# Low parts of gathered rows and of a pair's output: from a VectorE subtraction to a TensorE product with minus the identity and a ScalarE copy

## The chip, the cores and the metric

One core of a Trainium2 chip. The metric is the device time of one execution in microseconds; lower is better. The work on the core is done by TensorE (matrix products, with its weight loads), VectorE, ScalarE and GpSimd; SyncE issues most of the loads. Each engine runs its own instructions in a fixed order and waits for the others only on semaphores.

## The reference

One decoder layer on 256 tokens of width 1024: a mixing sub-layer (short convolution, Conformer convolution and cross-attention behind one input projection, gated and merged) and then a hierarchical mixture of experts, with which this case deals. For each token the router chooses one of 4 groups and in it 2 of 8 experts, each a SwiGLU MLP with 512 inner channels:

```
for e in range(N_EXPERTS):          # 32
    gate, up = jnp.split(z @ w_gate_up[e], 2, axis=-1)
    y = y + combine[..., e:e + 1] * ((jax.nn.silu(gate) * up) @ w_down[e])
return rms_norm(x + y, final_norm_g)
```

All of it is float32.

## The kernel before

**Two parts of every number.** TensorE works on float32r, which keeps fewer bits of the mantissa than float32. To keep precision, a value is split in a high part (a copy to float32r) and a low part (the value minus its high part), and the products that matter are summed. Weights come from HBM as float32 in units of 2 MB of two halves, 128 x 2048 each. For every half ScalarE makes the high part (`make_hi`, `expert_hi`, line 579) and VectorE the low part (`make_lo`, `expert_lo`, line 933). Four buffers of each are in use in the expert part (three of `hi`/`lo`, and `hi_last`/`lo_last`), so the high part of half N waits until TensorE has used half N-4 (`half_used`).

**The expert part** takes the 32 experts as 16 pairs (expert e and e+16), one pair in one `step`. A token belongs to at most one slot of either expert; a pair takes up to 64 slots per expert, and 16 pairs take one round for these inputs. `step(0, 0)` and `step(0, 1)` stand ahead of a loop with two steps per turn, seven turns. A pair has 12 halves: 8 of gate and up weights and 4 of down weights. The code of a step counts its halves from 0 to 11 for TensorE; ScalarE and VectorE run ahead, so their step goes from half 2 to half 13, of which 12 and 13 are halves 0 and 1 of the next pair. Only in the first step is it otherwise (up to half 9, and no down weights).

TensorE, in the order of `step` (line numbers of the products in brackets):
- `gate_or_up` halves 0 and 1 [1325], 8 products of 128x512 for each half;
- `combine` [1349], in the step of pair i for pair i-2: 8 products that add `put` times that pair's output (high and low part) into PSUM banks 0 to 3, which hold the residual sum. It waits for `y_lo_made`;
- halves 2 and 3;
- `gather(i + 1)` [1313]: 48 bf16 products of 128x128 that pick the next pair's rows into banks 6 and 7 (`DN`);
- halves 4 and 5; then the small slot products [1387, 1391], whose end is signalled as `slotted`;
- halves 6 and 7, the transposition of the gate half (`fold2`) [1401];
- `down` halves 8 and 9 [1339], which use h of pair i-1, into `DN` again, after `xeT_made`;
- the transposition of the up half [1411], `down` halves 10 and 11.

ScalarE: high parts of halves 2 to 5, the gate copy `gu_sb` [638], halves 6 and 7, the high part of the gathered rows `xeT` [485], half 8, `put` [648] (it waits for `comb_slot_made`), halves 9 and 10, the up copy [655], half 11, silu [661], halves 12 and 13, the high part of `hT` [617] (it waits for h), the high part of the output of pair i-1, `y_hi` [612].

VectorE: low parts of halves 2 to 7, the low part of the gathered rows (`xeT_lo`, line 998), `slot_weights` [1056, 1059] (it waits for `slotted`; its end is `comb_slot_made`), halves 8 and 9, `make_pick` [1006, 1008], halves 10 to 12, h [1091] (it waits for `silu_made` and `up_folded`; the profile calls the tile `silu_sb`), half 13, the low part of `hT` [1049], the two low parts of the output (`y_out_lo`, line 1063), which read `DN`.

Every order is written out by hand. SyncE issues a unit's load when the two low parts of the unit that held the slot before are made (`lo_made`); six slots are in use.

After the loop TensorE does the last `combine` but one, four `down` halves of the last pair and the last `combine`; then the final norm and the stores follow.

Of the kernel before, what the change touches and what calls it, by code (L numbers as in the profile page):

```python
# [22 lines left out]
P = 128  # L23
# [69 lines left out]
def hybrid_moe_kernel(nc, x, mem, w_dense, w_experts, w_route, cols, rows, consts, out):  # L93
    ctx = ExitStack()
    with ctx:
# [53 lines left out]

        part = at("part", S0, [2, T])  # L150
# [60 lines left out]
        silu_made, h_made, h_hi, h_lo = map(sem, ("silu_made", "h_made", "h_hi", "h_lo"))  # L211
        y_hi_made, y_lo_made, combined = map(sem, ("y_hi_made", "y_lo_made", "combined"))
# [175 lines left out]
        def _(act):  # L388
# [217 lines left out]
            nc.scalar.activation(ident_bf[:, :], ident, ACT.Copy).then_inc(ident_made, 1)  # L606
            expert_xeT(0, 0)

# [10 lines left out]
            def step(j, r):  # L619
# [11 lines left out]
                if start:  # L631
                    more(4, 5)
                else:
                    more(2, 3, 4, 5)
# [13 lines left out]
                nc.scalar.activation(put[:, r, :], G0[:, T:2 * T], ACT.Copy).then_inc(put_made, 1)  # L648
                more(9)
# [23 lines left out]
            with act.Fori(1, last_turn + 1) as j:  # L673
                step(j, 0)
                step(j, 1)
            expert_hi(last_turn, 2 * STEP - 4, 2)
# [17 lines left out]
        def _(dve):  # L694
# [371 lines left out]
            def step(j, r):  # L1066
                first = isinstance(j, int)
                i = 2 * j + r
                start = first and i == 0
                at_half = 0 if start else STEP * r - 4  # L1070

                def more(*halves):
                    for k in halves:
                        expert_lo(j, at_half, k)

                if start:
                    more(4, 5, 6, 7)
                else:
                    more(2, 3, 4, 5, 6, 7)
                xeT_lo(i + 1, (r + 1) % 2)  # L1080
                slot_weights(i, r)
                more(8, 9)
                make_pick(r, slice(r + 2, r + 3) if first else bass.ds(2 * j + (r + 2), 1))
                if not start:
                    more(10, 11, 12)
                dve.wait_ge(silu_made, i + 1)
                dve.wait_ge(up_folded, i + 1)
                if not start:
                    dve.wait_ge(h_lo, i)
                up = G1[:, 0:4 * SLOTS].rearrange("p (f o s) -> p f o s", o=1, s=SLOTS).to_broadcast([P, 4, 2, SLOTS])  # L1090
                nc.vector.tensor_tensor(h_sb[:, :, :, :], silu_sb[:, :, :, :], up, ALU.mult).then_inc(h_made, 1)  # L1091
                if not start:
                    more(13)
                hT_lo(i)
                if not start:
                    dve.wait_ge(y_hi_made, i)
                    for g in range(2):
                        y_out_lo(g, DN[g], y_lo_made)
# [25 lines left out]
        def _(pe):  # L1124
# [179 lines left out]
            def gather(i, par):  # L1304

                pe.wait_ge(pick_made, 2 * TT * i + TT)
                for c in range(KT):
                    dst = ps[:, 6 + c // 4, c % 4 * 2 * SLOTS:(c % 4 + 1) * 2 * SLOTS]
                    for k in range(3 * TT):
                        part_, t = k // TT, k % TT  # L1310
                        if isinstance(i, int) and i == 0 and c == 0:
# [3 lines left out]
                                  start=(k == 0), stop=(k == 3 * TT - 1))  # L1315
# [36 lines left out]

            seed(2)
# [3 lines left out]
            def step(j, r, q):  # L1357
# [9 lines left out]
                if not first:  # L1367
                    pe.wait_ge(put_made, i - 1)
                    pe.wait_ge(y_lo_made, 2 * i - 2)
                    combine(r)  # L1370
                gate_or_up(j, at_half, 2, r)
                gate_or_up(j, at_half, 3, r)
# [6 lines left out]
                gate_or_up(j, at_half, 5, r)  # L1379

# [43 lines left out]

            pe.wait_ge(put_made, 2 * last_turn + 1)
            pe.wait_ge(y_lo_made, 4 * last_turn + 2)
            combine(0)
            pe.wait_ge(silu_made, 2 * last_turn + 2)
            pe.wait_ge(h_made, 2 * last_turn + 2)
            pe.wait_ge(h_lo, 2 * last_turn + 2)  # L1430
            for k in range(4):
                down(last_turn, 2 * STEP - 4, k, k // 2, (G0, G1))
# [57 lines left out]
```

## Time and profile before

| | us |
|---|---|
| runs (median of 3) | 932.5 (930.64 to 933.02) |
| the profiled execution, its own time | 932.25 |
| its span | 930.4 |
| PE (TensorE products) busy | 873.7, 94% |
| PEld (weight loads) busy | 747.8, 80% |
| DVE (VectorE) busy | 820.6, 88% |
| ACT (ScalarE) busy | 621.9, 67% |
| POOL (GpSimd) busy | 10.8, 1% |
| loads and stores | 270.64 MB, mean 291 GB/s |

The expert part lasts from about 403 us to the end. Busy time counts an instruction from its start to its end in the record. Records of neighbours overlap: a VectorE remainder has 2.29 us in the record, while the next one starts 2.20 us after it; a full product has 0.39 us, while the next starts 0.23 us after it. The time that an instruction takes from its engine is therefore read as its pitch, the distance to the start of the next one.

### The profile page before, as it was taken

The numbers are of one execution on the slowest core, as the hardware profiler recorded it, in microseconds if no ns is written. First come the engines' busy times: TensorE is split into PE (matmuls) and PEld (weight loads), VectorE is DVE, ScalarE is ACT, GpSimd is POOL, SyncE is SP. The second block draws the span as 40 slices with busy tenths as digits, with TensorE's granted clock in tenths as the row PEclk, the third lists the DMA queues.
The fourth block names the chain that finished last, engine by engine and source line by source line (L and its number), as shares of the span: only waits on it lengthen the run. The fifth ranks groups of instructions, "written<-read, shape, count | busy, mean of one in ns | idle before, by whom it ended". The sixth has DMA issues, their size and how long they took to land.

```text
span 930.4 us, 14506 instructions
## 1 busy us (share of the span) xinstructions
PE 873.7 (94%) x5670; PEld 747.8 (80%) x5670; DVE 820.6 (88%) x872; ACT 621.9 (67%) x537; POOL 10.8 (1%) x19
## 2 busy tenths in 40 slices
PE   5999999999999899788999999999999999999975
PEld 5999999999899899567777777777777777777764
DVE  5368999999967867688999999999999999999993
ACT  6563434345454664657887888887888788887882
POOL 0110000000000000020000000000000000000000
PEclk9999999999999999989999999999999999999997
DMA  9853645455342496438999999999999999999921
GB/s 378 373 182 117 230 140 210 153 192 201 122 175 91 182 367 253 172 104 320 384 384 398 408 399 399 385 416 392 400 396 410 396 394 394 406 399 397 397 75 46
DMA packets 20147, 270.64 MB, mean 291 GB/s; under 512 B 2192, under 2 KB 2448, under 8 KB 3856
## 3 DMA queue, kind: packets, MB, share of 16 engines
q1 hardware_dynamic: 19696, 268.59, 73.3%
q10 hardware_dynamic: 416, 1.57, 0.5%
q8 instruction: 24, 0.39, 0.2%
q14 instruction: 11, 0.09, 0.0%
HBM read 269.10 MB, written 1.05 MB: 290 GB/s over the span
## 4 chain that ended last, share of the span: by engine, by line
PE 40%; DVE 31%; issue 18%; ACT 8%; DVEq 1%; DMA 1%; ACTq 0%; SPq 0%
DVE lo L933 10%; PE ps L1154 9%; PE ps L1156 9%; PE ps L1155 9%; DVE lo_last L933 8%; ACT hi L579 7%; PE ps L1325 5%; DVE lo L705 2%; DVE conv L792 2%; PE ps L1169 1%; PE ps L1171 1%; PE ps L1170 1%; DVE y_lo L1063 1%; DVE hT L1049 1%; DVE silu_sb L1091 1%
## 5 line engine op out<-in xcount | busy, mean ns | idle before, releaser
L933 DVE TENSOR_TENSOR lo<-raw,hi 128x2048 fp32r<-128x2048 f32 x142 | 323.6, 2289 | 8.7 <-ACT hi L579 7.8
L579 ACT ACTIVATE hi<-raw 128x2048 fp32r<-128x2048 f32 x141 | 264.3, 1909 | 3.5 <-PE ps L1325 3.5
L1325 PE MATMUL ps<-hi,xeT 128*128 128x512 f32 x384 | 159.1, 414 | 15.7 <-DVE lo L933 11.7
L705 DVE TENSOR_TENSOR lo<-raw,hi 128x2048 fp32r<-128x2048 f32 x62 | 141.8, 2289 | 28.1 <-ACT hi L397 26.7
L1154 PE MATMUL ps<-inA,hi 128*128 128x256 f32 x576 | 164.3, 285 | 1.6 <-DVE lo L705 1.1
L397 ACT ACTIVATE hi<-raw 128x2048 fp32r<-128x2048 f32 x63 | 120.7, 1915 | 63.4 <-PE ps L1156 41.0
L1155 PE MATMUL ps<-inA,hi 128*128 128x256 f32 x576 | 163.0, 283 | 0.0
L1156 PE MATMUL ps<-inA,lo 128*128 128x256 f32 x576 | 163.0, 283 | 0.0
L1325 PE MATMUL ps<-lo,xeT 128*128 128x512 f32 x384 | 151.4, 394 | 0.0
L1154 PEld LDWEIGHTS ps<-inA,hi 128*128 128x128 f32 x576 | 110.6, 192 | 2.6 <-DVE lo L705 2.5
L1325 PEld LDWEIGHTS ps<-hi,xeT 128*128 128x128 f32 x384 | 72.6, 189 | 48.4 <-DVE lo L933 31.8
L1155 PEld LDWEIGHTS ps<-inA,hi 128*128 128x128 f32 x576 | 110.6, 192 | 0.1
L1156 PEld LDWEIGHTS ps<-inA,lo 128*128 128x128 f32 x576 | 110.5, 192 | 0.0
L933 DVE TENSOR_TENSOR lo_last<-raw,hi_last 128x2048 fp32r<-128x2048 f32 x48 | 109.8, 2287 | 0.0
L792 DVE SCALAR_TENSOR_TENSOR conv<-u_sb,col,conv 128x255 f32<-128x255 f32 (+29 forms) x240 | 94.2, 467 | 0.0
L579 ACT ACTIVATE hi_last<-raw 128x2048 fp32r<-128x2048 f32 x48 | 91.6, 1909 | 0.0
L1325 PEld LDWEIGHTS ps<-lo,xeT 128*128 128x128 f32 x384 | 72.8, 190 | 13.4
L1154 PE MATMUL ps<-inB,hi 128*128 128x256 f32 x256 | 72.7, 284 | 0.9 <-DVE lo L705 0.9
L1155 PE MATMUL ps<-inB,hi 128*128 128x256 f32 x256 | 72.4, 283 | 0.0
L1156 PE MATMUL ps<-inB,lo 128*128 128x256 f32 x256 | 72.4, 283 | 0.0
L1339 PE MATMUL ps<-hi,hT 128*128 128x512 f32 x192 | 65.0, 420 | 0.9
L1339 PE MATMUL ps<-lo,hT 128*128 128x512 f32 x192 | 60.1, 394 | 0.0
(215 smaller groups left out, 1228.4 us busy)
## 6 DMA issues: line engine op xcount, KB each, us to landing
raw<-in_w_experts SPq DMA_DIRECT2D x96, 2048.0 KB, 9.8
raw<-in_w_dense SPq DMA_DIRECT2D x29, 2048.0 KB, 7.7
raw<-in_w_dense SPq DMA_DIRECT2D x2, 1024.0 KB, 8.2
x_sb<-in_x SPq DMA_DIRECT2D x1, 1024.0 KB, 4.9
mem_sb<-in_mem SPq DMA_DIRECT2D x1, 1024.0 KB, 15.5
x_again<-in_x ACTq DMA_DIRECT2D x1, 1024.0 KB, 5.0
out<-x SPq DMA_DIRECT2D x2, 512.0 KB, 2.7
ffn_row<-in_rows ACTq DMA_DIRECT2D x1, 512.0 KB, 7.3
```

The source lines that it names most:

```text
L397: return nc.scalar.activation(conv_half(hi, N), raw_half(slot, h), ACT.Copy)
L579: nc.scalar.activation(expert_half(hi, N0), raw_flat(slot, k % 2), ACT.Copy).then_inc(hi_made, 1)
L705: nc.vector.tensor_tensor(conv_half(lo, N), raw_half(slot, h), conv_half(hi, N).bitcast(f32), ALU.subtract).then_inc(lo_made, 1)
L792: nc.vector.scalar_tensor_tensor(conv[:, c, shift:T], u_sb[:, c, 0:T - shift], w, conv[:, c, shift:T], ALU.mult, ALU.add).then_inc(conv_st ...
L933: nc.vector.tensor_tensor(expert_half(lo, N0), raw_flat(expert_slot(m), k % 2), expert_half(hi, N0).bitcast(f32), ALU.subtract).then_inc(l ...
L1049: nc.vector.tensor_tensor(hT[:, :, :, SLOTS:2 * SLOTS], h_sb[:, :, :, :], hT[:, :, :, 0:SLOTS].bitcast(f32), ALU.subtract).then_inc(h_lo, 1)
L1063: nc.vector.tensor_tensor(y_lo[g][:, :], bank, y_hi[:, g * 512:(g + 1) * 512].bitcast(f32), ALU.subtract).then_inc(done, 1)
L1154: mm(dst, w_hi[:, k, c * P:(c + 1) * P], acts[:, 0, k, :], start=(k == 0), stop=False)
L1155: mm(dst, w_hi[:, k, c * P:(c + 1) * P], acts[:, 1, k, :], start=False, stop=False)
L1156: last = mm(dst, w_lo[:, k, c * P:(c + 1) * P], acts[:, 0, k, :], start=False, stop=(k == KT - 1))
L1325: last = mm(dst, xeT[:, par, 4 * (k % 2) + kt, k // 2 % 2, :], expert_half(w, N)[:, kt * 512:(kt + 1) * 512], start=(k % 4 == 0 and kt == ...
L1339: last = mm(DN[g], hT[:, 2 * h + kt, x, :], expert_half(w, N)[:, a:a + 512], start=(x == 0 and h == 0 and kt == 0 and w is hi), stop=(x == ...
```

## The change

VectorE gives up two kinds of low parts in every pair. Instead TensorE adds minus the high part, a product of the high part with `minus_ident`, onto the PSUM banks that still hold the full value, and ScalarE copies the rest to float32r.

- Gathered rows: `xeT_remainder`, two products of 512 columns, stands behind half 5 and ahead of the slot products on TensorE; `expert_xeT_lo`, one copy of 128x1024, stands behind `put` and ahead of half 9 on ScalarE. VectorE's `xeT_lo` stays only for the first pair.
- Output of a pair: `y_remainder`, two products, stands behind half 1 on TensorE; `y_out_lo`, two copies of 128x512, stands between halves 4 and 5 on ScalarE. VectorE's stays only for the last pair.
- `combine` moves from between halves 1 and 2 to behind half 3, ahead of `gather`; after the loop it moves from ahead of the four `down` halves to between the second and the third.
- `gather` sets the start flag once for each bank instead of once for each of the four column groups in it.
- `minus_ident` is made once, by a ScalarE copy of 128x128.

```diff
--- before.py
+++ after.py
@@ -146,6 +146,8 @@
         put = at("put", A0 + 12 * KB, [2, T], r32)
         ident_bf = at("ident_bf", S0 + 2 * KB, [P], bf16)
         fold2 = at("fold2", S0 + 2 * KB + 512, [2, SLOTS])
+
+        minus_ident = at("minus_ident", S0 + 4 * KB, [P], r32)
 
         part = at("part", S0, [2, T])
         square_out = at("square_out", S0, [512])
@@ -209,6 +211,7 @@
         gate_out, up_out, slotted, comb_slot_made = map(sem, ("gate_out", "up_out", "slotted", "comb_slot_made"))
         fold2_made, gate_folded, up_folded = map(sem, ("fold2_made", "gate_folded", "up_folded"))
         silu_made, h_made, h_hi, h_lo = map(sem, ("silu_made", "h_made", "h_hi", "h_lo"))
+        xeT_rest, y_rest = sem("xeT_rest"), sem("y_rest")
         y_hi_made, y_lo_made, combined = map(sem, ("y_hi_made", "y_lo_made", "combined"))
         sumsq3, out_made, stored = map(sem, ("sumsq3", "out_made", "stored"))
         last_hi, last_lo = sem("last_hi"), sem("last_lo")
@@ -604,7 +607,19 @@
             act.wait_ge(x2_made, 4)
             expert_hi(0, 0, 3)
             nc.scalar.activation(ident_bf[:, :], ident, ACT.Copy).then_inc(ident_made, 1)
+            nc.scalar.activation(minus_ident[:, :], ident, ACT.Copy, scale=-1.0).then_inc(ident_made, 1)
             expert_xeT(0, 0)
+
+            def expert_xeT_lo(i, par):
+
+                act.wait_ge(xeT_rest, i)
+                nc.scalar.activation(xeT[:, par, :, :, SLOTS:2 * SLOTS], gathered_view(), ACT.Copy).then_inc(xeT_made, 1)
+
+            def y_out_lo(count):
+
+                act.wait_ge(y_rest, count)
+                for g in range(2):
+                    nc.scalar.activation(y_lo[g][:, :], DN[g], ACT.Copy).then_inc(y_lo_made, 1)
 
             def y_out(i, used):
 
@@ -631,7 +646,10 @@
                 if start:
                     more(4, 5)
                 else:
-                    more(2, 3, 4, 5)
+                    more(2, 3, 4)
+                    if not isinstance(j, int):
+                        y_out_lo(i - 1)
+                    more(5)
                 act.wait_ge(half_used, used + 4)
                 if not start:
                     act.wait_ge(gate_folded, i)
@@ -646,6 +664,7 @@
                 act.wait_ge(comb_slot_made, i + 1)
                 act.wait_ge(slotted, i + 1)
                 nc.scalar.activation(put[:, r, :], G0[:, T:2 * T], ACT.Copy).then_inc(put_made, 1)
+                expert_xeT_lo(i + 1, (r + 1) % 2)
                 more(9)
                 if not start:
                     more(10)
@@ -673,6 +692,7 @@
             with act.Fori(1, last_turn + 1) as j:
                 step(j, 0)
                 step(j, 1)
+            y_out_lo(2 * last_turn + 1)
             expert_hi(last_turn, 2 * STEP - 4, 2)
             expert_hi(last_turn, 2 * STEP - 4, 3)
             act.wait_ge(half_used, 2 * STEP * last_turn + (DENSE + 2 * STEP))
@@ -1077,7 +1097,6 @@
                     more(4, 5, 6, 7)
                 else:
                     more(2, 3, 4, 5, 6, 7)
-                xeT_lo(i + 1, (r + 1) % 2)
                 slot_weights(i, r)
                 more(8, 9)
                 make_pick(r, slice(r + 2, r + 3) if first else bass.ds(2 * j + (r + 2), 1))
@@ -1092,10 +1111,6 @@
                 if not start:
                     more(13)
                 hT_lo(i)
-                if not start:
-                    dve.wait_ge(y_hi_made, i)
-                    for g in range(2):
-                        y_out_lo(g, DN[g], y_lo_made)
 
             step(0, 0)
             step(0, 1)
@@ -1312,7 +1327,7 @@
                             pe.wait_ge((z_part0, z_part1, z_part2)[part_], t + 1)
                         last = mm(dst, z_parts[:, part_, t, c * P:(c + 1) * P],
                                   pick2[:, par, t, :, :].rearrange("p x s -> p (x s)"),
-                                  start=(k == 0), stop=(k == 3 * TT - 1))
+                                  start=(k == 0 and c % 4 == 0), stop=(k == 3 * TT - 1), skip_group_check=True)
                 last.then_inc(gathered, 1)
 
             def gate_or_up(j, at_half, k, par):
@@ -1350,6 +1365,23 @@
                                       start=False, stop=False, skip_group_check=True)
                     last.then_inc(combined, 1)
 
+            def y_remainder(count):
+
+                pe.wait_ge(y_hi_made, count)
+                for g in range(2):
+                    last = mm(DN[g], minus_ident[:, :], y_hi[:, g * 512:(g + 1) * 512], start=False, stop=True,
+                              skip_group_check=True)
+                last.then_inc(y_rest, 1)
+
+            def xeT_remainder(i, par):
+
+                pe.wait_ge(xeT_hi, i + 1)
+                for a in range(2):
+                    last = mm(DN[a], minus_ident[:, :],
+                              xeT[:, par, 4 * a:4 * a + 4, :, 0:SLOTS].rearrange("p c x s -> p (c x) s"),
+                              start=False, stop=True, skip_group_check=True)
+                last.then_inc(xeT_rest, 1)
+
             seed(2)
             gather(0, 0)
             seed(3)
@@ -1365,11 +1397,13 @@
                 gate_or_up(j, at_half, 0, r)
                 gate_or_up(j, at_half, 1, r)
                 if not first:
+                    y_remainder(i - 1)
+                gate_or_up(j, at_half, 2, r)
+                gate_or_up(j, at_half, 3, r)
+                if not first:
                     pe.wait_ge(put_made, i - 1)
                     pe.wait_ge(y_lo_made, 2 * i - 2)
                     combine(r)
-                gate_or_up(j, at_half, 2, r)
-                gate_or_up(j, at_half, 3, r)
                 gather(i + 1, (r + 1) % 2)
                 if not start:
                     pe.wait_ge(h_made, i)
@@ -1377,6 +1411,9 @@
                     pe.wait_ge(loops_made, 1)
                 gate_or_up(j, at_half, 4, r)
                 gate_or_up(j, at_half, 5, r)
+                if start:
+                    pe.wait_ge(ident_made, 2)
+                xeT_remainder(i + 1, (r + 1) % 2)
 
                 pe.wait_ge(gate_out, i + 1)
                 pe.wait_ge(pick_made, 2 * TT * (i + 1))
@@ -1422,14 +1459,17 @@
                 step(j, 0, bass.ds(j % TURNS * 2, 1))
                 step(j, 1, bass.ds(j % TURNS * 2 + 1, 1))
 
+            y_remainder(2 * last_turn + 1)
+            pe.wait_ge(silu_made, 2 * last_turn + 2)
+            pe.wait_ge(h_made, 2 * last_turn + 2)
+            pe.wait_ge(h_lo, 2 * last_turn + 2)
+            down(last_turn, 2 * STEP - 4, 0, 0, (G0, G1))
+            down(last_turn, 2 * STEP - 4, 1, 0, (G0, G1))
             pe.wait_ge(put_made, 2 * last_turn + 1)
             pe.wait_ge(y_lo_made, 4 * last_turn + 2)
             combine(0)
-            pe.wait_ge(silu_made, 2 * last_turn + 2)
-            pe.wait_ge(h_made, 2 * last_turn + 2)
-            pe.wait_ge(h_lo, 2 * last_turn + 2)
-            for k in range(4):
-                down(last_turn, 2 * STEP - 4, k, k // 2, (G0, G1))
+            down(last_turn, 2 * STEP - 4, 2, 1, (G0, G1))
+            down(last_turn, 2 * STEP - 4, 3, 1, (G0, G1))
             pe.wait_ge(put_made, 2 * last_turn + 2)
             pe.wait_ge(last_lo, 2)
             combine(1)
```

## Rows read from the trace of the kernel before

**Rows 1.** Windows: from:to, length, PE PEld DVE ACT POOL busy (x), clock, DMA share, GB/s.
```profile
340.00:350.00 10.00, 10.00 (x86) 10.00 (x85) 6.91 (x9) 3.19 (x4) 0.00 (x0) 1.00 1.01 431
...
500.00:850.00 350.00, 338.65 (x1909) 260.67 (x1908) 346.37 (x256) 288.91 (x210) 0.00 (x0) 1.00 0.99 399
...
908.00:910.00 2.00, 2.00 (x6) 1.58 (x5) 2.00 (x2) 0.00 (x0) 0.00 (x0) 0.50 0.03 8
```

**Rows 2.** Waits from 500 to 850 us: us in total, times, longest.
```profile
ACT put L648 <- DVE comb_slot L1059: 15.9, 11, 1.4
...
DVE lo L933 <- ACT hi L579: 3.0, 11, 0.3
```

**Rows 3.** Timeline of VectorE, one pair: start, length, line, operation.
```profile
636.12 1.22 DVE L998 TENSOR_TENSOR xeT<-ps,xeT 128x1024 fp32r<-128x1024 f32 x1
637.26 0.28 DVE L1056 TENSOR_TENSOR fold<-cst,ps 128x128 f32<-128x128 f32 x1
...
637.52 4.64 DVE L933 TENSOR_TENSOR lo<-raw,hi 128x2048 fp32r<-128x2048 f32 x2
642.08 0.49 DVE L1006 TENSOR_TENSOR pick<-cst,rank_tab 128x128 bf16<-128x128 f32 x2
...
642.87 2.29 DVE L933 TENSOR_TENSOR lo<-raw,hi 128x2048 fp32r<-128x2048 f32 x1
...
649.48 0.68 DVE L1091 TENSOR_TENSOR silu_sb<-silu_sb,ps 128x512 f32<-128x512 f32 x1
...
652.28 0.69 DVE L1049 TENSOR_TENSOR hT<-silu_sb,hT 128x512 fp32r<-128x512 f32 x1
652.88 1.29 DVE L1063 TENSOR_TENSOR y_lo<-ps,y_hi 128x512 fp32r<-128x512 f32 x2
654.08 2.29 DVE L933 TENSOR_TENSOR lo<-raw,hi 128x2048 fp32r<-128x2048 f32 x1
656.28 2.29 DVE L933 TENSOR_TENSOR lo_last<-raw,hi_last 128x2048 fp32r<-128x2048 f32 x1
...
901.73 0.68 DVE L1091 TENSOR_TENSOR silu_sb<-silu_sb,ps 128x512 f32<-128x512 f32 x1
```

**Rows 4.** Timeline of ScalarE, the same pair.
```profile
637.64 0.39 ACT L648 ACTIVATE put<-ps 128x256 fp32r<-128x256 f32 x1 [1.44 <-DVE comb_slot L1059]
637.92 3.72 ACT L579 ACTIVATE hi<-raw 128x2048 fp32r<-128x2048 f32 x2
...
650.26 0.64 ACT L617 ACTIVATE hT<-silu_sb 128x512 fp32r<-128x512 f32 x1 [2.15 <-DVE silu_sb L1091]
650.79 1.01 ACT L612 ACTIVATE y_hi<-ps 128x1024 fp32r<-128x1024 f32 x1
651.70 1.90 ACT L579 ACTIVATE hi<-raw 128x2048 fp32r<-128x2048 f32 x1
```

**Rows 5.** Timeline of TensorE's products, the same pair.
```profile
627.14 0.50 PE L1325 MATMUL ps<-hi_last,xeT 128*128 128x512 f32 x1
...
629.09 2.85 PE L1313 MATMUL ps<-pick,z_parts 128*128 128x128 bf16 x48
631.75 0.47 PE L1325 MATMUL ps<-hi,xeT 128*128 128x512 f32 x1
...
635.57 0.27 PE L1391 MATMUL ps<-ident_bf,pick 128*128 128x128 bf16 x2
...
654.40 0.39 PE L1349 MATMUL ps<-y_hi,put 128*128 128x512 f32 x1
...
656.01 0.39 PE L1349 MATMUL ps<-y_lo,put 128*128 128x512 f32 x1
656.42 0.50 PE L1325 MATMUL ps<-hi,xeT 128*128 128x512 f32 x1
```

**Rows 6.** Timeline of TensorE's products at the end.
```profile
906.47 0.80 PE L1349 MATMUL ps<-y_hi,put 128*128 128x512 f32 x1 [4.69 <-DVE y_lo L1063]
```

## The prediction

> **What bounds the kernel now.** I read the busy time by stretches first. Over the 350 us in the middle of the expert part VectorE is busy 346.37 us, TensorE 338.65 and ScalarE 288.91, with the DMA engines at a share of 0.99 and 399 GB/s [rows 1]. Two things look full there, VectorE and the DMA. The waits of the same stretch tell them apart: VectorE waits 3.0 us in all, for ScalarE's high parts, ScalarE waits 15.9 us at the copy of `put` for VectorE's slot weights, and no wait for a DMA of expert weights is among them [rows 2]. Earlier, while TensorE still worked on dense weights, the DMA moved 431 GB/s [rows 1], so 399 is the pace at which slots come free.
>
> The order of one pair's work is in the timelines of the three engines [rows 3 to 5]. VectorE does twelve remainders of weight halves at a pitch of 2.20 us (654.08 to 656.28), the remainder of the gathered rows (pitch 1.14), two of the pair's output (pitch 1.20 together), the two small products of `slot_weights`, the picks, h and its remainder. A pair takes (901.73 - 649.48) / 8 = 31.53 us from one h to the next [rows 3]. So VectorE is the bound, with no dependency loop longer than its own work.
>
> **What the change takes from VectorE.** 1.14 + 1.20 = 2.34 us a pair. By that alone a pair would take 29.2 us.
>
> **What it adds.** TensorE gets four products of 512 columns, at the pitch of `combine`'s, (656.01 - 654.40) / 7 = 0.23 us [rows 5], together 0.92. The row stream of `xeT` comes in runs of 64 elements, which no product of this shape here has; bounds are nothing beyond 0.46 for the two, and twice that; I take 0.46, as every full product here has that pitch. ScalarE gets one copy of two banks at 0.91 (`y_hi`, 650.79 to 651.70, has the shape) and two of one bank, some 1.0 together [rows 4]. Its `minus_ident` copy runs once, in a time when it is idle: nothing. The changed start flags of `gather` cost nothing.
>
> **What it moves.** This decides. `combine`, 8 x 0.23 = 1.84 us, ran between halves 1 and 2, where TensorE waited for VectorE anyway (0.41 us is left of that wait at 656.42, behind it [rows 5]). Now it stands behind half 3, ahead of `gather`, and the `xeT` remainder stands ahead of the slot products. VectorE's `slot_weights` waits for these. Behind `slot_weights`, ScalarE does `put`, the new copy of the low rows, and only then the high part of half 9. And once h is made, ScalarE does the high part of hT, `y_hi` and then the high part of half 2, while VectorE no longer has `y_lo` to fill that time. Each is a true dependency or the fixed order of one engine, so they close into one loop, once round for each pair. From the end of the remainder of half 3:
>
> - TensorE starts 0.05 later (656.37 to 656.42); half 3 takes 1.95 (627.14 to 629.09); `combine` 1.84; `gather` 2.66 (629.09 to 631.75); halves 4 and 5 and the slot products 4.09 (631.75 to 635.84); the remainder 0.46 [rows 3, 5]: 11.05.
> - Handed to VectorE, 0.05; from its first small product to `put` 0.38 (637.26 to 637.64); `put` 0.28; the low rows 0.91; the high part of half 9 1.90 + 0.05 [rows 3, 4]: 14.62.
> - VectorE: half 9 2.20; picks 0.79; halves 10 to 12 6.61 (642.87 to 649.48) [rows 3]: 24.22. h begins.
> - h to ScalarE 0.78 (649.48 to 650.26); hT and `y_hi` 1.44; half 2's high part 1.90 + 0.05 [rows 3, 4]: 28.39.
> - VectorE: half 2 2.20, half 3 to its end 2.29 [rows 3]: **32.88 us**.
>
> No pair can be shorter than this loop: 1.35 us more than 31.53. The same in VectorE's terms: it waits for the slot products (four remainders after half 3 it is through at about 9.1, they come at 11.1: 2.0), for half 9 (through with half 8 at 13.56, goes on at 14.62: 1.06) and for half 2 (through at 27.6, goes on at 28.39: 0.77). That is 3.8 us of new waiting for 2.34 saved.
>
> I looked for a wait later than the ones in the loop. Low output: ScalarE copies it behind the high part of half 4 and is through about when the remainder of half 3 ends, some 1.9 us before `combine` asks; nothing. Half 5's high part, now 1.0 later, comes 0.2 ahead of VectorE, half 6's 0.3 behind it; both vanish in the 2.0 that VectorE waits next. The low rows are ready 2.6 us before the products of half 8 ask. TensorE's own work is 108 products of 0.23, `gather` 2.66 and some 2 us of small products, 29.6 us; its waits in the new order are about 0.9 and 1.1 us. SyncE's loads need 2,097,152 x 6 bytes in 32.88 us, 383 GB/s: less than now.
>
> **The sum.** Pairs 0 and 1 have no `combine` and lose part of VectorE's work: an estimate of -0.5 us. From half 3 of pair 2 to half 3 of pair 15 are 13 loops: 13 x 1.35 = +17.5. From there to the last h the loop takes 24.22, before 22.44 (658.57 to 649.48 + 31.53): +1.8. At the end, TensorE waited 4.69 us for `y_lo` and began `combine` at 906.47, 4.74 after h [rows 6]. Now it goes on with half 0 when the low part of hT is there, 0.60 + 2.20 + 0.69 = 3.5 after h, a gain of 1.2. Before, the granted clock was 0.50 there (908 to 910 [rows 1]), the lower of its levels, 1.2 GHz, after that long idle spell; it may fall for a shorter time, the spells being shorter. Between 1.2 and 3.9 I take 1.8, nearer the first, as TensorE still idles over 2 us. Sum: -0.5 + 17.5 + 1.8 - 1.8 = +17.0. The profiled execution took 932.25 us (span 930.4), near the median of 932.5; so 949.3 for such an execution, and **949.5** as a median.
>
> **Rivals.**
> *VectorE's saving comes through.* If my reading of the orders were wrong at one of the three waits, the bound would be TensorE's 29.6 us plus its starts after waits, about 30.0: 15 pairs x 1.5 = 22 us, 910. For it speaks that VectorE is busy 99% [rows 1]; against it, that it must wait for products issued after `combine`. The slot products would have to come over 2 us sooner. Chance 0.06. The Trainium skill, Perfetto Trace Analysis, Identifying the Most-Contended Engine, says that the engine with the highest occupancy is to be optimized first. It would by itself expect a gain here. The occupancy of this trace agrees with its premise; whether its advice pays, this trace doesn't show.
>
> *The DMA is the bound and hides all.* Its share of 0.99 to 1.00 [rows 1] says so; then nothing changes: 932.5. Against it stand 431 GB/s at 340 us and the waits [rows 1, 2]. It would need a pair time that stays at 31.53, below my loop. Chance 0.03. The Trainium skill, DMA: Bandwidth & Descriptors, Where 436 GB/s comes from, names about 358 GB/s a core as what binds loads from HBM, though it also measures more for a core alone. By 358 a pair would take some 35 us, an estimate; this trace's 399 and 431 GB/s speak against it.
>
> *The clock falls each pair.* TensorE's two waits of about 1 us could bring the lower level with them. At half rate for some 3 us it would lose 1.5 a pair: 949.5 + 14 x 1.5 = 970. A wait of 0.4 to 0.7 us brings none now (clock 1.00 from 500 to 850 [rows 1]). Chance 0.04.
>
> *The forecast,* the loop: 0.87.
>
> **Range and chances.** The terms leave room: the strided stream adds up to 0.46 x 13 = 6 us, handings of 0.05 could be 0.10 (four of them: 2.6 us), starts without a bubble take 0.1 off (1.3 us), pairs 0 and 1 and the end +-2. So the likeliest case spans 944 to 957; 943 to 958 leaves out the rivals, 0.13, and a little of the forecast's own. Over 0.3%, or 2.8 us, is about what a measurement of this kernel can tell from no change. Faster 0.06, same 0.03, slower 0.91.
>
> **What would show it.** In the profile after: one h to the next 32.9 us; VectorE idle about 2 us ahead of the fold product, released by TensorE's slot products, 1 us ahead of half 9 and 0.8 ahead of half 2, both released by ScalarE; ScalarE's idle ahead of `put` small change, its copies 0.9 and 2 x 0.5; DMA near 383 GB/s; clock 1.00. A pair time near 30 us would refute the loop, one near 31.5 would say that transfers or an equal loop hold it; a wait at the products of half 8 or at `combine` would mean that the copies, not the order, are late.

## The result, and where the time went

The changed kernel takes 949.64 us (median, 948.8 to 950.92) against 932.76 (930.64 to 933.13): a ratio of 1.0187, 95% interval 1.0167 to 1.0207. The profiled execution has a span of 948.1 us, before 930.4. The forecast was 949.5, with a range of 943 to 958.

The middle of the expert part, in the windows of the changed kernel (columns as in [rows 1]):

```profile
500.00:850.00 350.00, 330.74 (x1898) 260.63 (x1896) 308.52 (x214) 301.11 (x237) 0.00 (x0) 1.00 0.98 383
```

VectorE has 308.52 us of work in 350 where it had 346.37 [rows 1], and the DMA moves 383 GB/s, as the longer pair asks for. TensorE has 330.74 for 338.65, ScalarE 301.11 for 288.91, and the clock is at 1.00: no engine's own work fills the time. What they wait for stands in the waits of the same stretch (us in total, times, longest):

```profile
DVE fold L1076 <- PE ps L1428: 21.4, 11, 1.9
DVE lo L953 <- ACT hi L582: 20.1, 32, 1.0
...
ACT put L666 <- DVE comb_slot L1079: 10.3, 11, 0.9
```

VectorE waits 21.4 us for the slot products (L1428 is the second of them, L1391 before) and 20.1 for high parts; before, it waited 3.0 for high parts and had no wait for TensorE that the view lists [rows 2]. ScalarE's own wait at `put`, for VectorE, is 10.3 for 15.9. The timeline of VectorE for one pair, with its waits in brackets:

```profile
640.12 2.29 DVE L953 TENSOR_TENSOR lo_last<-raw,hi_last 128x2048 fp32r<-128x2048 f32 x1
644.36 0.29 DVE L1076 TENSOR_TENSOR fold<-cst,ps 128x128 f32<-128x128 f32 x1 [1.94 <-PE ps L1428]
...
644.63 2.28 DVE L953 TENSOR_TENSOR lo<-raw,hi 128x2048 fp32r<-128x2048 f32 x1
647.89 2.29 DVE L953 TENSOR_TENSOR lo<-raw,hi 128x2048 fp32r<-128x2048 f32 x1 [0.97 <-ACT hi L582]
...
657.50 0.69 DVE L1110 TENSOR_TENSOR silu_sb<-silu_sb,ps 128x512 f32<-128x512 f32 x1
...
661.65 2.29 DVE L953 TENSOR_TENSOR lo<-raw,hi 128x2048 fp32r<-128x2048 f32 x1 [0.67 <-ACT hi L582]
...
670.81 2.29 DVE L953 TENSOR_TENSOR lo<-raw,hi 128x2048 fp32r<-128x2048 f32 x1 [0.26 <-ACT hi L582]
```

The three waits of the forecast are there in their places: 1.94 us ahead of the first small product, released by TensorE's slot products, 0.97 ahead of half 9 and 0.67 ahead of half 2, both released by ScalarE; the 0.26 ahead of half 6 is spent in time that VectorE would wait for the slot products anyway. Then the reason for each, in the timeline of ScalarE:

```profile
644.75 0.39 ACT L666 ACTIVATE put<-ps 128x256 fp32r<-128x256 f32 x1 [0.93 <-DVE comb_slot L1079]
645.03 1.02 ACT L616 ACTIVATE xeT<-ps 128x1024 fp32r<-128x1024 f32 x1
645.94 3.71 ACT L582 ACTIVATE hi<-raw 128x2048 fp32r<-128x2048 f32 x2
...
658.82 1.01 ACT L627 ACTIVATE y_hi<-ps 128x1024 fp32r<-128x1024 f32 x1
659.73 1.90 ACT L582 ACTIVATE hi<-raw 128x2048 fp32r<-128x2048 f32 x1
```

and in the timeline of TensorE's products:

```profile
635.28 0.40 PE L1364 MATMUL ps<-y_hi,put 128*128 128x512 f32 x1
...
637.11 2.85 PE L1328 MATMUL ps<-pick,z_parts 128*128 128x128 bf16 x48
639.77 0.47 PE L1340 MATMUL ps<-hi,xeT 128*128 128x512 f32 x1
...
643.53 0.61 PE L1380 MATMUL ps<-xeT,minus_ident 128*128 128x512 f32 x2
...
644.05 0.27 PE L1428 MATMUL ps<-ident_bf,pick 128*128 128x128 bf16 x2
...
662.41 0.62 PE L1372 MATMUL ps<-y_hi,minus_ident 128*128 128x512 f32 x2
664.00 0.50 PE L1340 MATMUL ps<-hi,xeT 128*128 128x512 f32 x1 [0.96 <-DVE lo L953]
```

`combine` runs from 635.28 to 637.11 and `gather` only then; the remainder product takes 0.45 us (643.53 to 643.98) ahead of the slot products. On ScalarE the low rows take 0.91 (645.03 to 645.94) between `put` and half 9, and `y_hi` is followed by half 2, which VectorE has been waiting for since the low part of hT. From one h to the next, over the 13 pairs from 2 to 15, the changed kernel takes 32.88 us (493.04 to 920.49), the one before 31.53 (491.86 to 901.73).

### The profile page after: what moved, and what is told of

The parts are those of the page before. It is cut to its first block, busy times and chain, and to the rows that moved or that the text cites. A ratio compares the mean times of both kernels' runs of the same rounds, so it can differ in the third digit from the quotient of the medians.

```text
span 948.1 us, 14626 instructions
## 1 busy us (share of the span) xinstructions
PE 880.8 (93%) x5732; PEld 759.8 (80%) x5732; DVE 787.3 (83%) x826; ACT 654.7 (69%) x584; POOL 10.7 (1%) x19
## 3 DMA queue, kind: packets, MB, share of 16 engines
HBM read 269.10 MB, written 1.05 MB: 285 GB/s over the span
## 4 chain that ended last, share of the span: by engine, by line
PE 53%; DVE 23%; issue 12%; ACT 10%; DMA 1%; DVEq 1%; ACTq 0%; SPq 0%
PE ps L1340 10%; PE ps L1169 9%; PE ps L1171 9%; PE ps L1170 9%; DVE lo L953 7%; ACT hi L582 6%; DVE lo_last L953 6%; PE ps L1328 5%; PE ps L1364 3%; DVE lo L725 2%; ACT xeT L616 2%; DVE conv L812 2%; PE ps L1184 1%; PE ps L1186 1%; PE ps L1185 1%
```

## The experiments

Two theories stood against each other. *The loop*: each pair must go once round a chain of TensorE, VectorE and ScalarE, whose length is set by the order of the instructions. *The load*: the change costs what it adds to TensorE and ScalarE, and order hardly counts. The pair times below are read between the starts of h on VectorE. The diffs are shortened: `@@ act @@`, `@@ dve @@` and `@@ pe @@` name the engine whose program a line belongs to, `...` stands for lines left out, and only the lines for a pair in the middle are shown, not those for the first pair and for the end.

| kernel | forecast us, pair | measured us (ratio to before, 95%) | pair |
|---|---|---|---|
| rows_only | 932, 31.47 | 931.99 (0.9991, 0.9979 to 1.0002) | 31.48 |
| output_only | 931, 31.51 | 932.19 (0.9986, 0.9973 to 0.9999) | 31.52 |
| combine_moved_only | 938.5, 31.94 | 947.72 (1.0164, 1.015 to 1.0178) | 31.93 or 33.15 |
| filled | 938, 31.94 | 938.06 (1.0061, 1.0042 to 1.008) | 31.93 |
| combine_back | 932.5, 31.65 | 931.81 (0.9994, 0.998 to 1.0007) | 31.61 |
| copy_later | 937, 31.97 | 936.66 (1.0048, 1.0029 to 1.0068) | 31.97 |
| half2_early | 939, 32.1 | 937.34 (1.0067, 1.0044 to 1.0091) | 32.10 |
| slots_early | 940, 32.2 | 940.25 (1.0087, 1.0065 to 1.0108) | 32.19 |
| three | 909, 30.0 | 913.17 (0.9802, 0.9786 to 0.9819) | 30.45 |
| four | 904, 29.8 | 908.47 (0.9742, 0.9723 to 0.9761) | 30.16 |

**Each half of the change alone.** rows_only keeps TensorE's and ScalarE's part for the gathered rows, and has the output and the end of the kernel as before (against the changed kernel):

```diff
@@ act @@
-                        y_out_lo(i - 1)
@@ dve @@
                 hT_lo(i)
+                if not start:
+                    dve.wait_ge(y_hi_made, i)
+                    for g in range(2):
+                        y_out_lo(g, DN[g], y_lo_made)
@@ pe @@
                 gate_or_up(j, at_half, 1, r)
                 if not first:
-                    y_remainder(i - 1)
+                    pe.wait_ge(put_made, i - 1)
+                    pe.wait_ge(y_lo_made, 2 * i - 2)
+                    combine(r)
                 gate_or_up(j, at_half, 2, r)
                 gate_or_up(j, at_half, 3, r)
-                if not first:
-                    pe.wait_ge(put_made, i - 1)
-                    pe.wait_ge(y_lo_made, 2 * i - 2)
-                    combine(r)
```

> The gathered rows as in the changed kernel, the pair's output as in the one before (VectorE's y_lo, combine between halves 1 and 2). Loop theory: from the end of half 3's remainder TensorE needs 1.95 + 2.66 + 3.75 + 0.46 + 0.34, the slot products are there at 9.26, VectorE is through at 9.0; put 0.66, low rows 0.91, half 9's high part 1.95: half 9 goes on at 12.78, h at 22.38, then 0.6 + 2.2 + 0.6 + 1.2 of VectorE and 4.49 for halves 2 and 3: 31.47 us a pair against 31.53 before. So 1.14 us less work on VectorE brings nothing: 932 us, within 0.3% of before. Rival, the cost is the added work on TensorE and ScalarE: half of the 17 us stays, 941. Rival, each saving pays for itself: 1.14 x 15 = 17 us less, 916.

output_only is the other half: VectorE's `xeT_lo` back, ScalarE's copy and `xeT_remainder` out.

```diff
@@ act @@
-                expert_xeT_lo(i + 1, (r + 1) % 2)
@@ dve @@
+                xeT_lo(i + 1, (r + 1) % 2)
                 slot_weights(i, r)
@@ pe @@
-                xeT_remainder(i + 1, (r + 1) % 2)
```

> The pair's output as in the changed kernel (y_remainder, y_lo on ScalarE, combine behind half 3), the gathered rows as before. Loop theory: slot products at 10.64 after half 3's remainder, VectorE through at 10.15; put at 11.02, half 9 at 13.25, h at 22.85, ScalarE's hT, y_hi and half 2 take 4.17 more, halves 2 and 3 4.49: 31.51 us a pair against 31.53. With the shorter end, 931 us, within 0.3% of before. Rival, added work: 941. Rival, each saving pays: 1.20 x 15 = 18 us less, 915.

Both kernels differ from the one before by 0.14% at most, and the pair times are the forecast ones to 0.01 us. VectorE gave up 1.14 or 1.20 us a pair and the pair became no shorter. The timeline of VectorE in rows_only, its waits alone:

```profile
599.63 2.29 DVE L949 TENSOR_TENSOR lo<-raw,hi 128x2048 fp32r<-128x2048 f32 x1 [0.29 <-ACT hi L582]
...
607.71 2.29 DVE L949 TENSOR_TENSOR lo<-raw,hi 128x2048 fp32r<-128x2048 f32 x1 [0.97 <-ACT hi L582]
```

It waits 0.97 + 0.29 = 1.26 us a pair for high parts, before 0.27 (3.0 us in 11 pairs [rows 2]): most of the 1.14 it was spared. So either half alone costs nothing, and the two together cost 17 us. The terms of the forecast say why. The same loop in the kernel before is 30.10 us long: 0.05 + 1.95 + 2.66 + 4.09 + 0.05 to VectorE, 0.38 + 0.28 + 1.95 to half 9, 9.60 to h, 0.60 + 2.20 + 0.60 + 1.20 of VectorE and 4.49. It was 1.4 us shorter than a pair. The gathered rows add 0.46 + 0.91 to it, which makes 31.47; the output adds `combine`'s 1.84 and takes 0.43 of `y_lo` off, 31.51; both together make 32.88. In each half alone the loop already is what a pair takes, but that is no longer than the 31.53 of before; only together do they make it longer.

**`combine` alone.** The kernel before, with `combine` behind half 3:

```diff
                 gate_or_up(j, at_half, 1, r)
-                if not first:
-                    pe.wait_ge(put_made, i - 1)
-                    pe.wait_ge(y_lo_made, 2 * i - 2)
-                    combine(r)
                 gate_or_up(j, at_half, 2, r)
                 gate_or_up(j, at_half, 3, r)
+                if not first:
+                    pe.wait_ge(put_made, i - 1)
+                    pe.wait_ge(y_lo_made, 2 * i - 2)
+                    combine(r)
```

> The kernel before, with combine behind half 3 and nothing else. Loop theory: slot products at 10.64, VectorE through at 10.15, half 9 goes on at 13.25, h at 22.85, VectorE's own 0.6 + 2.2 + 0.6 + 1.2 and 4.49: 31.94 us a pair, 0.41 more than before, 14 times: 938.5 us. Rival, added work is the cost: nothing is added, 932.8.

The time, 947.7, is far above both. The pair times are of two kinds: 31.93, the loop's, for six of the fourteen from h of pair 1 to h of pair 15, and 33.15 for eight. The timeline of TensorE's products in this kernel, ahead of half 2:

```profile
628.36 0.39 PE L1325 MATMUL ps<-lo,xeT 128*128 128x512 f32 x1
630.64 0.50 PE L1325 MATMUL ps<-hi,xeT 128*128 128x512 f32 x1 [1.89 <-DVE lo L933]
```

and its windows behind two such waits (columns as in [rows 1], the clock third from the end):

```profile
664.00:666.00 2.00, 2.00 (x6) 1.56 (x5) 2.00 (x2) 1.15 (x1) 0.00 (x0) 0.50 1.01 426
630.00:634.00 4.00, 3.26 (x13) 2.40 (x14) 4.00 (x3) 3.23 (x2) 0.00 (x0) 1.00 0.98 418
```

After the wait that ended at 662.6 the granted clock was 0.50, 1.2 GHz; after the wait that ended at 630.6 it was 1.00. Where `combine` no longer stands, TensorE waits 1.86 to 1.89 us in every pair, and behind eight of the fourteen the clock fell: 2 us of work behind each of these show 0.50 to 0.61, and the pairs in which they lie are the eight of 33.15. To see whether the clock is the whole cause, `filled` puts products that add nothing into the wait:

```diff
+            nc.scalar.activation(zero[:, :], ident, ACT.Copy, scale=0.0).then_inc(ident_made, 1)
...
                 gate_or_up(j, at_half, 1, r)
+                if not first:
+                    pe.wait_ge(ident_made, 2)
+                    pe.wait_ge(y_hi_made, i - 1)
+                    for n in range(4):
+                        mm(G0, zero[:, :], y_hi[:, n % 2 * 512:(n % 2 + 1) * 512], start=False, stop=False,
+                           skip_group_check=True)
                 gate_or_up(j, at_half, 2, r)
```

> The run with combine moved only gave 31.93 us for some pairs, as the loop has it, and 33.15 for the others, where the granted clock was at 0.50 after TensorE's wait of 1.89 us ahead of half 2. This kernel adds, behind half 1, four products of a zero matrix with y_hi onto the gate bank: 0.92 us of TensorE's time inside that wait, nothing on the loop. If the clock is the cause of the long pairs, the wait falls to about 0.97, all pairs take 31.94 and the time is 938 us. If the long pairs have another cause (loads, an alternation of buffers), they stay, and it is 947 or more.

All pairs take 31.93, and the time falls by 9.7 us, for four more products a pair. The window over the middle of the expert part, with a mean clock of 0.97 where `combine` is moved only:

```profile
500.00:850.00 350.00, 324.50 (x1866) 263.07 (x1867) 335.62 (x248) 283.52 (x205) 0.00 (x0) 0.97 0.98 386
```

and the same window of `filled`, with 1.00:

```profile
500.00:850.00 350.00, 332.91 (x1935) 268.31 (x1933) 342.93 (x253) 288.70 (x210) 0.00 (x0) 1.00 0.99 394
```

**The order of the three engines.** combine_back has `combine` behind half 1 in the changed kernel, with `y_remainder` behind half 0 and ScalarE's `y_lo` behind half 2:

```diff
@@ act @@
-                    more(2, 3, 4)
+                    more(2)
                     if not isinstance(j, int):
                         y_out_lo(i - 1)
-                    more(5)
+                    more(3, 4, 5)
@@ pe @@
                 gate_or_up(j, at_half, 0, r)
+                if not first:
+                    y_remainder(i - 1)
                 gate_or_up(j, at_half, 1, r)
                 if not first:
-                    y_remainder(i - 1)
+                    pe.wait_ge(put_made, i - 1)
+                    pe.wait_ge(y_lo_made, 2 * i - 2)
+                    combine(r)
                 gate_or_up(j, at_half, 2, r)
                 gate_or_up(j, at_half, 3, r)
-                if not first:
-                    pe.wait_ge(put_made, i - 1)
-                    pe.wait_ge(y_lo_made, 2 * i - 2)
-                    combine(r)
```

> The changed kernel with combine between halves 1 and 2 again; y_remainder stands behind half 0, and ScalarE's y_lo behind the high part of half 2. Loop theory: combine's 1.84 us leave the loop, but ScalarE's y_lo now stands ahead of half 3's high part, which puts 0.6 of it back: 31.65 us a pair, 1.23 less than 32.88, 14 times: 932.5 us. Rival, added work is the cost: 949.6 as the changed kernel.

All of the added work is in this kernel, and it takes no longer than the one before. Then three reorderings, each alone, with the same work as the changed kernel. copy_later:

```diff
@@ act @@
-                expert_xeT_lo(i + 1, (r + 1) % 2)
                 more(9)
+                expert_xeT_lo(i + 1, (r + 1) % 2)
```

half2_early, where half 14 of a step is half 2 of the next one:

```diff
@@ act @@
-                    more(2, 3, 4)
+                    more(3, 4)
...
-                    more(12, 13)
+                    more(12, 13, 14)
```

slots_early, with the slot products and their waits as a function (here `slot_products()` also stands for the lines that are taken out):

```diff
@@ pe @@
                 gather(i + 1, (r + 1) % 2)
+                slot_products()
...
                 gate_or_up(j, at_half, 4, r)
                 gate_or_up(j, at_half, 5, r)
...
                 xeT_remainder(i + 1, (r + 1) % 2)
-                slot_products()
```

> The changed kernel with ScalarE's copy of the low rows behind the high part of half 9 instead of ahead of it. Loop theory: half 9 goes on at 13.71 instead of 14.62 after half 3's remainder: 31.97 us a pair, 0.91 less, 14 times: 937 us. VectorE's wait for half 9 falls from 0.97 to about 0.1. Rival, the amount of ScalarE's and TensorE's work is the cost, not its place: 949.6.

> The changed kernel with ScalarE's high part of the next pair's half 2 ahead of hT's high part, into the 2.15 us in which ScalarE waits for h. Loop theory: VectorE's wait of 0.67 to 0.77 for half 2 goes: 32.1 us a pair, 14 times 0.77: 939 us. Rival, place does not matter: 949.6.

> The changed kernel with TensorE's slot products right behind gather, ahead of halves 4 and 5. Loop theory: VectorE no longer waits 1.94 for them, but ScalarE's copy of the low rows still waits for the remainder product behind half 5, at 11.05, and half 9's high part stands behind it: half 9 goes on at 13.96 instead of 14.62. So of the 2 us only 0.66 is had: 32.2 us a pair, 940 us, and VectorE's wait moves to half 9. Rival, the loop is through the slot products alone: 1.94 less a pair, 922.

The first two give back the length of the link that they take out of the loop, 0.91 and 0.78 us a pair. The third is the telling one. It takes a wait of 1.94 us away and gains 0.69. The timeline of VectorE in slots_early, its waits alone:

```profile
607.55 2.29 DVE L953 TENSOR_TENSOR lo<-raw,hi 128x2048 fp32r<-128x2048 f32 x1 [1.33 <-ACT hi L582]
610.73 2.29 DVE L953 TENSOR_TENSOR lo<-raw,hi 128x2048 fp32r<-128x2048 f32 x1 [0.89 <-ACT hi L582]
...
624.49 2.29 DVE L953 TENSOR_TENSOR lo<-raw,hi 128x2048 fp32r<-128x2048 f32 x1 [0.67 <-ACT hi L582]
```

No wait for TensorE is left on VectorE. 1.33 us ahead of half 8 and 0.89 ahead of half 9 have come in its place, both for ScalarE: half 8's high part waits for the buffer of half 4, half 9's stands behind the copy of the low rows, which waits for the remainder product behind half 5. The wait ahead of half 8 was not in the forecast; it lies inside the time that half 9 would have taken anyway.

**All at once.** `three` has the three reorderings together, `four` also sets `combine` and, behind it, the slot products behind half 4:

> All three reorderings at once: slot products behind gather, the copy of the low rows behind half 9, half 2's high part ahead of hT's. Loop theory: none of VectorE's three waits is left, VectorE needs 28.75 us a pair, TensorE's own work 29.6 and some starts, so TensorE is the bound: about 30.0 us a pair, 909 us, below both kernels. If the DMA has its limit at the 431 GB/s seen, 29.2 us is its part, no wait. Rival, the added work is the cost: 949.6; rival, transfers hold the pair at 31.5: 931.

`four` against `three`:

```diff
-                    combine(r)
                 gather(i + 1, (r + 1) % 2)
-                    slot_products()
                 gate_or_up(j, at_half, 4, r)
+                    combine(r)
+                    slot_products()
                 gate_or_up(j, at_half, 5, r)
```

> The three reorderings, and combine behind half 4 with the slot products behind it. With three reorderings a pair takes 30.45 us; TensorE's products have 29.3 of it, and a loop is left through combine: half 3's remainder, half 3, combine, gather, half 4 (10.9 with ScalarE's high part of half 8, which waits for half 4's buffer), then VectorE from half 8 to the next half 3, 19.1: 30.0 and some starts. With combine out of it that loop is 28.2; TensorE's 29.3 and a few starts are the bound: 29.8 us a pair, 904 us. Rival: the DMA, which would have to give 422 GB/s, comes short (414 was its mean with three, 431 its highest before): 30.3 and 911.

Both are faster than both kernels: 19.6 and 24.5 us under the kernel before, 36 and 41 under the changed one, with its work unchanged. They need the change as well as the order: VectorE's own work in the kernel before is a pair of 31.53 us less 0.27 of waits, 31.3, so no reordering alone could bring a pair of 30.45 or 30.16. The reorderings were not tried on the kernel before. The window of the middle in `three`:

```profile
500.00:850.00 350.00, 346.47 (x2048) 283.01 (x2047) 331.12 (x233) 323.29 (x254) 0.00 (x0) 1.00 1.00 414
```

and in `four`:

```profile
500.00:850.00 350.00, 348.13 (x2050) 285.19 (x2048) 334.54 (x234) 326.70 (x255) 0.00 (x0) 1.00 1.00 417
```

TensorE is busy 348.13 us of 350 in `four`, where it was 330.74 in the changed kernel, and the DMA gives 417 GB/s, with no wait for a DMA in the list of waits of this stretch. Both stay above their forecasts, by 0.45 and 0.36 us a pair. In `three` the 1.33 us ahead of half 8 stayed, which the forecast had as gone: half 8's high part waits for the buffer of half 4, and `combine` stands ahead of half 4, which is why `four` moves it. That loop is the pair in `three`: 10.75 us from the end of half 3's remainder to half 8 on VectorE (618.52 to 629.27) and 19.71 from there to the end of the next half 3, 30.46 together. The expectation of `three` had no such loop, and that of `four` had it 0.5 short, at 10.9 + 19.1. The timeline of VectorE in `four`, its waits alone:

```profile
599.88 2.29 DVE L954 TENSOR_TENSOR lo<-raw,hi 128x2048 fp32r<-128x2048 f32 x1 [1.06 <-ACT hi L582]
...
622.04 2.29 DVE L954 TENSOR_TENSOR lo<-raw,hi 128x2048 fp32r<-128x2048 f32 x1 [0.26 <-ACT hi L582]
...
630.05 2.29 DVE L954 TENSOR_TENSOR lo<-raw,hi 128x2048 fp32r<-128x2048 f32 x1 [1.05 <-ACT hi L582]
```

and of ScalarE, the high part of half 9:

```profile
628.10 1.92 ACT L582 ACTIVATE hi<-raw 128x2048 fp32r<-128x2048 f32 x1 [0.88 <-PE ps L1341]
```

What is left is 1.05 us ahead of half 9, whose high part waits 0.88 us for TensorE to give the buffer of half 5 back. That is one more loop, through the four buffers of weight halves: half 3, `gather`, half 4, `combine`, the slot products and half 5 on TensorE, half 9's high part, then VectorE to the next half 3. By the forecast's terms it is 10.59 + 2.00 + 9.60 + 7.89 = 30.1 us. The expectation had worked the buffers out for half 8 only. In the trace this loop closes without a gap: the remainder of half 3 ends at 617.38, TensorE starts half 3 at 617.44 and has no wait that the timeline lists up to the end of half 5, half 9's high part starts at 628.10 and its remainder at 630.05, and from there VectorE doesn't wait until the next half 3 is done at 647.56, 30.18 us after the first. TensorE's own products, with some 29 us of the pair, are close behind; no run separates the two.

## Why the forecast was right

*The loop.* Forecast 32.88 us a pair, measured 32.88; against 31.53, 1.35 for each of 13 pairs, 17.6 us. Single terms: the remainder product 0.45 for 0.46, so the rows in runs of 64 elements cost nothing extra; low rows 0.91; ScalarE's two copies of `y_lo` 0.95 for 1.0. The waits came out at 1.94, 0.97, 0.67 and 0.26 for 2.0, 1.06, 0.77 and 0.3; they are differences of the loop to VectorE's own arrival, and only the loop sets the time.

*The rest of the sum.* Up to h of pair 2 the forecast gave -0.5 + 1.8 = +1.3, measured +1.18 (493.04 for 491.86). The end was to give back 1.8 and gave 1.1: from the last h to the end of the span 27.61 us for 28.67. This term was off in size, and the clock is the reason. The timeline of TensorE's products there:

```profile
922.86 0.73 PE L1372 MATMUL ps<-y_hi,minus_ident 128*128 128x512 f32 x2 [2.30 <-ACT y_hi L627]
924.21 1.21 PE L1354 MATMUL ps<-hi,hT 128*128 128x512 f32 x2 [0.62 <-DVE hT L1069]
...
937.21 0.47 PE L1364 MATMUL ps<-y_hi,put 128*128 128x512 f32 x1 [2.17 <-DVE y_lo L1083]
...
937.83 0.63 PE L1364 MATMUL ps<-y_hi,put 128*128 128x512 f32 x1
```

TensorE went on with half 0 at 924.21, 3.7 us after h for the forecast 3.5, a gain of 1.0 for 1.2. Two waits of 2.30 and 0.62 us, with only two products between them, also brought the lower clock; its eight products cost 1.6 us more than at the full clock, where the long wait before had cost 2.8 (906.47 to 912.94). But behind the wait of 2.17 us ahead of the last `combine` the lower clock came again: products at 0.43 us from 937.83 on, 1.3 us in all. The forecast had nothing for that. In the kernel before it had not come, the timeline of TensorE's products there:

```profile
920.74 0.47 PE L1349 MATMUL ps<-y_hi,put 128*128 128x512 f32 x1 [2.17 <-DVE y_lo L1063]
...
921.51 0.40 PE L1349 MATMUL ps<-y_lo,put 128*128 128x512 f32 x1
```

It can't be put down to the change. rows_only has the same instructions at the end as the kernel before, and the same wait, and there it came (timeline of TensorE's products in rows_only):

```profile
919.13 0.47 PE L1364 MATMUL ps<-y_hi,put 128*128 128x512 f32 x1 [2.17 <-DVE y_lo L1079]
...
920.82 0.63 PE L1364 MATMUL ps<-y_hi,put 128*128 128x512 f32 x1
```

Its next product starts 0.42 us later, at 921.24. In copy_later and slots_early, which have the end of the changed kernel, it stayed away; in nine of the twelve profiled executions it came. From the last h to the end of the span the four kernels with the old end take 28.0 to 29.7 us. So the 0.7 us by which this term is off is no more than what executions with the same instructions there differ by. 1.18 + 17.58 - 1.06 = 17.7 us, the difference of the spans. The medians differ by 16.9, beside a forecast of 17.0; that it is met to 0.1 us is luck, as single executions of the kernel before spread over 2.5 us. The 1.35 us a pair are not.

*The rivals.* "VectorE's saving comes through" is excluded for this order and true for another: in `three` and `four` 1.08 and 1.37 of the 2.34 us a pair do. By the Trainium skill, Perfetto Trace Analysis, Identifying the Most-Contended Engine, the busiest engine is to be optimized first. rows_only and output_only do this and nothing comes of it by itself; in `three` and `four` it pays, together with the reorderings, which take no work from any engine and bring 36 to 41 us against the changed kernel. The same page's section Optimization Strategy asks what blocks the busy engine and who releases it; the three waits above and their releasers named the links that the reorderings move. "The DMA is the bound": 417 GB/s in `four` exclude it. The Trainium skill, DMA: Bandwidth & Descriptors, Where 436 GB/s comes from, names some 358 GB/s as a core's limit from HBM, and the page has a higher measurement for a core alone beside it; this core, which worked alone, agrees with the latter. "The clock falls each pair" did not happen in the changed kernel: the waits of 0.96 to 1.00 us ahead of half 2 never brought it. It happened in combine_moved_only, where the wait is 1.89. Of the difference the two `y_remainder` products fill 0.46, and VectorE comes 1.20 - 0.67 = 0.53 us sooner without its `y_lo`; that leaves 0.90, near the 0.96 to 1.00 seen.

*What the forecast of an experiment missed.* For combine_moved_only the loop was right and the clock left out: 9.2 us. A wait of about 2 us could have been worked out beforehand: between its remainders of half 1 and half 2 VectorE does 0.60 + 1.20 us of other work and then 2.20 of half 2, while TensorE, without `combine`, has only the 1.95 of half 1. That the clock would fall behind it no row of the kernel before showed.

## What to carry to other kernels

Before taking work from the busiest engine, add up every loop through the other engines and compare its length with that engine's own work: here the loop was 1.4 us shorter, and the change took 2.34 us a pair off VectorE and put 2.78 onto the loop. Work that fills a wait cost nothing here (combine_back, 31.61 us a pair with all the added work); moved behind the instruction that ended the wait, `combine` lengthened the loop, and the hole that it left cost clock as well. When an engine with a fixed order makes results for several others, put first what another engine will wait for soonest: the change alone cost 17 us, and with three reorderings, four places in the order of a pair, it is 19.6 us under the kernel before.

## What the runs showed of the hardware

- With waits of TensorE of 1.86 to 1.89 us once in each pair, the granted clock fell to 0.50 behind eight of fourteen; with waits of 0.94 to 1.00 us at the same place (`filled` and the changed kernel) behind none. A pair behind a fall takes 33.15 us for 31.93, 1.2 more.
- Behind one and the same wait of 2.17 us near the end the clock fell to 0.50 in rows_only (921 to 923 us) and stayed at 1.00 in the kernel before (921 to 923 us), with the same instructions there.
- Four products of a zero matrix in each pair, 0.92 us of TensorE for the four, made the kernel 9.7 us faster (947.72 to 938.06).
- A product of 512 columns read in runs of 64 elements has the pitch of one with contiguous columns, 0.23 us (0.45 for two in the changed kernel).
- The DMA, with loads of 2 MB from HBM, moved 417 GB/s over 350 us in `four`, beside three engines 93 to 99% busy.
